# Diffusion backbone on one core: paired first up-projection tiles, a joint last group of down-projection tiles, and modulation rows staged in dead buffers

### What is the reference?

```python
mod = (silu(cond) @ w_ada + b_ada)[:, None, :]           # 1024 x 6144 per layer
sh1, sc1, g1, sh2, sc2, g2 = split(mod, 6)
h = rmsnorm(x, norm1) * (1 + sc1) + sh1
proj = h @ w_in                                          # then four groups of attention/conv heads
x = x + g1 * (concat([y_a, y_b, y_c, y_d]) @ w_out)
h = rmsnorm(x, norm2) * (1 + sc2) + sh2
u = conv3(h @ w_up, conv_ff)                             # 1024 x 5632, width-3 depthwise
ua, ub = split(u, 2)
x = x + g2 * ((silu(ua) * ub) @ w_down)                  # 2816 x 1024
# after both layers: y = rmsnorm(x, final_norm)
```

### What does the change do?

- The first two up-projection items of each layer's MLP are multiplied together, tile of H by tile of H.
- The down-projection items of the last two pairs form one group behind the last up-projection items: each output tile sums both pairs in PSUM and DVE adds it, times the gate, straight to X. DN (pairs 0 to 8) is added to X before that, while the last pair is convolved. Squares for the next norm are summed between these additions.
- The 16 w_ada items at a layer's head no longer pass through RW. Layer 0 has ten buffers of its own for them; layer 1 has nine, laid over DN, CF and neighbouring space, filled once these are dead.
- W_hi and W_lo have three slots of 1024 columns (before: two of 1408), and the second w_in chunk (352 columns), before two items of four tiles of H, becomes four items of two.
- In the helper `three` the three products of one piece follow each other; before, the two pieces alternated.

```diff
...
-TOKEN_ITEMS = [(ch, k, n) for ch, n in ((0, 2), (1, 4), (2, 2)) for k in range(0, KT, n)]
+TOKEN_ITEMS = [(ch, k, 2) for ch in range(3) for k in range(0, KT, 2)]
...
-RAW, SPL = 3, 2
-RMAX = 4 * 352
+NATTADA = NADA - 8 * ADA_A
+NRAW = NATTADA + NW
+NAS = 10
+RAW, SPL = 3, 3
+RMAX = 1024
+NDM, NDN = 6 * (PAIRS - 2) + 6, 8 * (PAIRS - 2)
+NBS = 9
...
+        def staged(l, x):
+
+            if l == 0:
+                return AS0[:, x % NAS, :], as_in[x % NAS], 16 * (x // NAS + 1)
+            b_ = x % NBS
+            rows = BS_D[:, b_, :] if b_ < 2 else BS_C[:, b_ - 2, :] if b_ < 4 else BS_N[:, b_ - 4, :]
+            return rows, bs_in[b_], 16 * (x // NBS + 1)
...
+            def stage_ada(l, x):
+
+                slots = NBS if l else NAS
+                if x >= slots:
+                    sp.wait_ge(aw_used, l * (8 * ADA_A) + x - slots + 1)
+                rows, landed_, _ = staged(l, x)
+                sp.dma_start(rows, ada_src(l, x)).then_inc(landed_, 16)
...
+                if l == 0:
+                    vectors()
+                    for x in range(8 * ADA_A):
+                        stage_ada(0, x)
...
+                    if l and r == RAW - 1:
                         vectors()
-                    if r == 8 * ADA_A:
+                        for x in range(NBS, 8 * ADA_A):
+                            stage_ada(l, x)
...
+                if l + 1 < DEPTH:
+
+                    for x in range(NBS):
+                        if x == 2:
+                            sp.wait_ge(g_lo, (l + 1) * 22)
+                        if x == 4:
+                            sp.wait_ge(x_pre, (l + 1) * KT)
+                        stage_ada(l + 1, x)
...
-                    for out, piece in zip(outs, pieces(mov)):
-                        ins = mm(out, stat[:, w, cols:cols + P], piece, st, sp_)
+                for x, out in enumerate(outs):
+                    for stat, mov, st, sp_ in ((W_hi, mhi, first, False), (W_hi, mlo, False, False),
+                                               (W_lo, mhi, False, last)):
+                        ins = mm(out, stat[:, w, cols:cols + P], pieces(mov)[x], st, sp_)
...
-                pe.wait_ge(dn_add, l * (8 * PAIRS) + 8)
-                for a in range(8 * ADA_A):
-                    ada_item(l, a, a // 8)
-                    if a == 4:
-                        pe.wait_ge(vec_in, l * (16 * NVEC) + 16 * NVEC)
-                        tr(PS[:, 3, 0:70], VR[:, :])
-                        tr(PS[0:96, 3, 70:72], VQ[:, :])
-                        tr(PS[:, 3, 72:138], VF[:, 0, :])
-                        tr(PS[:, 3, 138:204], VF[:, 1, :]).then_inc(v_tr, 1)
-                    if a == 7:
+                def vector_rows():
+
+                    pe.wait_ge(vec_in, l * (16 * NVEC) + 16 * NVEC)
+                    tr(PS[:, 3, 0:70], VR[:, :])
+                    tr(PS[0:96, 3, 70:72], VQ[:, :])
+                    tr(PS[:, 3, 72:138], VF[:, 0, :])
+                    tr(PS[:, 3, 138:204], VF[:, 1, :]).then_inc(v_tr, 1)
+                if l == 0:
+                    vector_rows()
+                else:
+                    pe.wait_ge(x_fin, l * KT + 5)
+                for x in range(8 * ADA_A):
+                    rows, landed_, value = staged(l, x)
+                    pe.wait_ge(landed_, value)
+                    ada_products(x % 8, PS[:, x // 8, 0:256], rows, x % 8 == 0, x % 8 == 7).then_inc(aw_used, 1)
+                    if l and x == 2:
+                        pe.wait_ge(x_fin, l * KT + 6)
+                        vector_rows()
+                    if x == (5 if l else 8):
                         statistics(l * 2)
-                    if a == 9:
-                        ada_rows(l, 0, PS[:, 2, :]).then_inc(ada_tr, 1)
-                    if a == 11:
+                    if x == (9 if l else 11):
                         spread_roots(l * 2)
-                ada_rows(l, 1, PS[:, 4, :]).then_inc(ada_tr, 1)
-
+                    if x == 12:
+                        ada_rows(l * 6, PS[:, 2, :]).then_inc(ada_tr, 1)
+                ada_rows(l * 6 + 1, PS[:, 4, :]).then_inc(ada_tr, 1)
...
+                def first_items(s):
+
+                    pe.wait_ge(w_lo, l * NW + (RAW + s + 2))
+                    for k in range(KT):
+                        pe.wait_ge(h_lo, l * (2 * KT) + (KT + k + 1))
+                        for e in range(2):
+                            ins = three(halves(e), wslot(l, s + e), P * k, (H_hi[:, k, :], H_lo[:, k, :]),
+                                        k == 0, k == KT - 1)
+                            if k == KT - 1:
+                                ins.then_inc(w_used, 1)
+
+                def gated_products(t, slot, gslot, first, last):
+
+                    for kc in range(2):
+                        ins = three(halves(t), slot, 512 * kc + P * t, (G_hi[:, gslot, kc, :], G_lo[:, gslot, kc, :]),
+                                    first and kc == 0, last and kc == 1)
+                    return ins
...
+                first_items(s0)
+                for e in range(2, 4):
+                    up_item(e, wslot(l, s0 + e), l * NW + (RAW + s0 + e + 1), lambda p: None)
...
+                    if b_ == 1 and isinstance(m, int):
+                        return
...
                 pe.wait_ge(g_lo, l * 22 + 22)
-                for q in range(2):
-                    s = NW - 2 + q
-                    down_item(q, s % SPL, (PAIRS - 1) % 2, l * NW + (RAW + s + 1),
-                              lambda t: pe.wait_ge(dn_add, l * (8 * PAIRS) + (8 + 8 * (PAIRS - 1) - 4 + 4 * q + t + 1)))
-
-
-            pe.wait_ge(dn_add, 8 * PAIRS * DEPTH + 8)
+                for p in range(2):
+                    s = NW - 4 + p
+                    pe.wait_ge(w_lo, l * NW + (RAW + s + 1))
+                    for t in range(4):
+                        if p == 0:
+                            pe.wait_ge(up_ev, l * 44 + (40 + t + 1))
+                        ins = gated_products(t, wslot(l, s), (PAIRS - 2 + p) % 2, p == 0, p == 1)
+                        if p == 1 and t < 3:
+                            ins.then_inc(dn_mm, 1)
+                    ins.then_inc(w_used, 1)
+                pe.wait_ge(w_lo, l * NW + (RAW + NW))
+                for t in range(4):
+                    pe.wait_ge(x_fin, (l + 1) * KT + (t + 1))
+                    for p in range(2):
+                        ins = gated_products(t, wslot(l, NW - 2 + p), (PAIRS - 2 + p) % 2, p == 0, p == 1)
+                        if t == 3:
+                            ins.then_inc(w_used, 1)
+                    if t < 3:
+                        ins.then_inc(dn_mm, 1)
...
+            def add_products(b0, t, gate):
+
+                for cond, x0, bank, c0, c1 in ((0, 0, b0, 0, HALF), (0, HALF, b0 + 1, 0, NLAT - HALF),
+                                               (1, CTX0, b0 + 1, NLAT - HALF, NLAT + NCTX - HALF)):
+                    x = X[:, t, x0:x0 + c1 - c0]
+                    ins = v.scalar_tensor_tensor(x, PS[:, bank, c0:c1], MOD[:, gate + t, cond:cond + 1], x,
+                                                 ALU.mult, ALU.add)
+                return ins
...
-                for t in range(1, KT):
+                for t in range(KT - 1 if l else 1, KT):
...
+                    def add_i(q):
+                        if last:
+                            for t in range(4 * q, 4 * q + 4):
+                                if t == 0:
+                                    dve.wait_ge(dn_add, (l + 1) * NDN + 8)
+                                residual(l, t)
+                        else:
+                            down_add(q, l * NDM + i * 6 + (3 * q - 6), l * NW + m * 12 + (SPL + s0 + 6 * b_ + 5 + q),
+                                     l * NDN + i * 8 + 4 * q)
...
-                for q in range(2):
-                    down_add(q, l * (6 * PAIRS) + (6 * (PAIRS - 1) + 3 * q), l * NW + (SPL + NW - 1 + q),
-                             l * (8 * PAIRS) + (8 * PAIRS + 4 * q))
-                    for t in range(4 * q, 4 * q + 4):
-                        dve.wait_ge(dn_add, l * (8 * PAIRS) + (8 * PAIRS + t + 1))
-                        residual(l, t)
...
+                dve.wait_ge(x_pre, (l + 1) * KT)
+                for t in range(KT):
+                    q, t4 = divmod(t, 4)
+                    if t4 < 3:
+                        dve.wait_ge(dn_mm, l * NDM + (NDM - 6 + 3 * q + t4 + 1))
+                    else:
+                        dve.wait_ge(w_used, l * NW + (SPL + NW - 2 + 2 * q))
+                    add_products(2 * t4, t, 40).then_inc(x_fin, 1)
+                    if t >= 2:
+                        add_square(2 * (l + 1), t - 1)
...
```

More of the change, by code:

```diff
@@ L89, in halves_of, with ring, wslot @@
     return 4 if kind == "w" and NPROJ <= n < NPROJ + NOUT and n % 2 == 0 else 1
+def ring(l, r):
+    return (l * NRAW + r) % RAW
+def wslot(l, s):
+    return (l * NW + s) % SPL
 def landed(l, r):
-    return 16 * (l * sum(halves_of(x) for x in range(r % RAW, NRAW, RAW))
```

(140 more changed lines are left out.)

148 lines of the change are left out of this document (64 added, 84 removed).

### What did one profiled run look like?

How to read it: one execution, slowest core, us unless ns; L and a number is a source line. 1 busy time by engine, 2 the same in 40 slices (tenths; PEclk the granted TensorE clock), 3 DMA queues, 4 the chain that set the end, 5 groups by cost and what they waited for, 6 DMA issues and landing times.

```text
span 1823.2 us, 29958 instructions
## 1 busy us (share of the span) xinstructions
PE 1694.8 (93%) x11702; PEld 1519.8 (83%) x11702; DVE 1049.0 (58%) x1663; ACT 607.8 (33%) x1105; POOL 541.8 (30%) x293
## 2 busy tenths in 40 slices
PE   5899998997999999999879999899799999999994
PEld 3789555797999999999748965569699999999994
DVE  3346445236766666666732745441576666666666
ACT  1522544425322223232242234452432222222223
POOL 0344010132343333434124420112234333333430
PEclk7899999998999999999969999999899999999997
DMA  7422541121222222222362245301122222222211
GB/s 275 117 70 73 186 129 47 36 70 35 81 70 79 70 72 78 69 81 69 102 190 80 70 135 162 94 24 47 47 70 70 80 70 70 80 74 76 69 46 58
DMA packets 147653, 155.99 MB, mean 86 GB/s; under 512 B 8136, under 2 KB 118260, under 8 KB 147572
## 3 DMA queue, kind: packets, MB, share of 16 engines
q1 hardware_dynamic: 147572, 154.87, 27.5%
HBM read 151.54 MB, written 3.31 MB: 85 GB/s over the span
## 4 chain that ended last, share of the span: by engine, by line
PE 61%; issue 20%; POOL 8%; ACT 5%; DMA 3%; DVE 3%; POOLq 0%; ACTq 0%; DVEq 0%; SPq 0%
PE PS L1072 56%; POOL W_lo L779 8%; PE PS L1076 5%; DMA RW<-in_w_ada_dram 2%; ACT HF L853 2%; ACT PT L825 1%; DMA RW<-in_w_in_dram 1%; ACT PR L952 1%; ACT H_hi L825 0%; DVE DN L1813 0%; DMA XIN<-in_x_sample_dram 0%; ACT W_hi L825 0%; DVE RW L1731 0%; DVE H_lo L1530 0%; DVE XN L1523 0%
## 5 line engine op out<-in xcount | busy, mean ns | idle before, releaser
L779 POOL TENSOR_TENSOR W_lo<-RW,W_hi 128x1024 fp32r<-128x1024 f32 x180 | 481.5, 2675 | 986.4 <-ACT W_hi L825 986.4
L1072 PE MATMUL PS<-H_hi,W_hi 128*128 128x384 f32 x1856 | 429.5, 313 | 17.7 <-DVE H_lo L1530 13.4
L1072 PE MATMUL PS<-H_lo,W_hi 128*128 128x384 f32 x1856 | 428.2, 312 | 0.0
L1072 PE MATMUL PS<-H_hi,W_lo 128*128 128x384 f32 x1856 | 427.6, 312 | 0.0
L1072 PEld LDWEIGHTS PS<-H_hi,W_hi 128*128 128x128 f32 x1856 | 287.6, 190 | 22.9 <-issue 13.5
L1072 PEld LDWEIGHTS PS<-H_hi,W_lo 128*128 128x128 f32 x1856 | 289.1, 191 | 0.0
L1072 PEld LDWEIGHTS PS<-H_lo,W_hi 128*128 128x128 f32 x1856 | 288.9, 190 | 0.0
L825 ACT ACTIVATE W_hi<-RW 128x1024 fp32r<-128x1024 f32 x180 | 192.5, 1069 | 237.3 <-PE PS L1072 212.1
L1785 DVE TENSOR_SCALAR CF<-U,VT 128x644 f32<-128x644 f32 x88 | 49.0, 556 | 254.3 <-ACT U L825 254.0
L1790 DVE SCALAR_TENSOR_TENSOR CF<-U,VT,CF 128x644 f32<-128x644 f32 x88 | 183.9, 2090 | 12.0 <-DVE CF L1787 2.9
L1072 PE MATMUL PS<-G_hi,W_hi 128*128 128x384 f32 x704 | 161.5, 311 | 3.8 <-DVE G_lo L1800 3.8
(11 more groups left out here) (180 smaller groups left out, 1917.0 us busy)
## 6 DMA issues: line engine op xcount, KB each, us to landing
RW<-in_w_ada_dram SPq DMA_DIRECT2D x96, 512.0 KB, 4.1
RW<-in_w_up_dram SPq DMA_DIRECT2D x88, 512.0 KB, 3.7
RW<-in_w_down_dram SPq DMA_DIRECT2D x44, 512.0 KB, 3.5
RW<-in_w_in_dram SPq DMA_DIRECT2D x28, 512.0 KB, 3.7
RW<-in_w_out_dram SPq DMA_DIRECT2D x32, 128.0 KB, 2.9
RW<-in_w_out_dram SPq DMA_DIRECT2D x8, 512.0 KB, 4.2
RW<-in_w_in_dram SPq DMA_DIRECT2D x4, 704.0 KB, 5.9
out_dram<-OUT SPq DMA_DIRECT2D x5, 512.0 KB, 4.3
```

What stands on the lines that cost most here:

```text
L779: nc.gpsimd.tensor_tensor(W_lo[:, slot, 0:width], RW[:, raw, 0:width], W_hi[:, slot, 0:width].bitcast(F32), ALU.subtract).then_inc(w_lo, 1)
L1072: return nc.tensor.matmul(out, lhsT, rhs, start=start, stop=stop, skip_group_check=True)
```

### What were the times without the change?

| | |
|---|---|
| time, median of 3 runs | 1823.89 us (1822.62 to 1824.08) |
| the profiled execution: its own time | 1825.15 us |
| the profiled execution: span in the trace | 1823.2 us |
| granted TensorE clock, mean | 0.961 |
| TensorE (PE) busy | 1694.8 us, 93% |
| DVE, ACT, POOL busy | 1049.0, 607.8, 541.8 us |
| HBM read and written | 151.54 and 3.31 MB |
| PE's largest waits in all | w_ada loads 23.2, H_lo 20.3, SUM (norm) 19.9 us |

### Faster or slower?

Run time stayed within half a per cent, down by 0.31%.

| | before | after |
|---|---|---|
| median, timed side by side, 13 runs each | 1824.34 us | 1818.5 us (1815.29 to 1821.03) |
| ratio after/before | | 0.9969, 95% interval 0.9961 to 0.9978 |
| profiled execution: its own time, span | 1825.15, 1823.2 us | 1815.29, 1813.5 us |
| granted TensorE clock, mean | 0.961 | 0.969 |

The change is faster by 0.31%, 5.8 us; 11.2 were forecast. The traces differ by 9.7 us: the profiled execution of after is the lowest of its 13, that of before 0.8 us above its median. Stretches are compared by the traces, kernels by medians and ratios. Each kernel of an experiment was timed side by side with the kernel before, which took 1823.77 to 1824.34 us; ratios are to it.

The account below looks back on a forecast made before the run. The prediction took TensorE to bound the MLP, with gains only at the edges: -9.6 - 4.5 - 2.4 + 5.3 = -11.2 us, so 1812.7 us, range 1804 to 1822; faster by over 0.2% was given 0.83.

Parts of the forecast that it names:

- MLP head: First two up items of each layer's MLP: sharing the wait for H tiles saves 4.8 us per layer, -9.6 in all.
- Start: Program start, w_ada loads: ten buffers remove the wait for three slots between 35 and 50 us, -4.5 us.
- The uncovered wait in front of the last down group: Last pair, each layer: TensorE waits for the last G_lo without two down items, 14.1 us, as cover.
- The 0.7 us more at low clock: Down matmuls behind the last G_lo: the longer TensorE pause costs about 0.7 us more at low clock.
- Layer boundary: Between layers: nine staged w_ada items and early squares repay +14.8; first projection matmul at about 935.5, not 937.94, -2.4 us.
- The strongest opposite case: Wait repaid at neither end, w_ada's last seven items setting +14.8 between layers: 1829.9 us; slower overall given 0.08.
- End of the kernel: After layer 1's MLP: only summing squares and DN additions are repaid, about 9.5 of 12 us, +5.3 us.
- the new order of the pieces: Inside the MLP: reordering keeps the number of matmuls and weight loads, so it was given no gain.

### Why was the prediction wrong in its size, and right in its direction?

The main cause of the 5.8 us: up to ten w_ada loads in flight at the start of the program in place of three. The first projection matmul came at 39.5 us in place of 51.8. With three buffers there again, all else as changed, it came at 51.3, and the kernel took 1829.5 us, 0.31% more than the old kernel (ratio 1.0031, interval 1.002 to 1.0042). Without this part the change would have been slower.

- **MLP head, forecast -9.6 us: the step that failed.** The forecast had the first two up items share the wait for H, 4.8 us per layer. Up to the end of the pair that is what happened: 16.3 us from its first matmul in place of 21.0. But it took the third item's weights as ready. ACT's program splits them only after it has evacuated the first product, which the pairing moves to the end of the pair, though slot and raw data were there long before (with the split put ahead of H, it was done some 20 us before the pair ended). TensorE waited 3.34 us for W_lo in each layer, and in layer 1 the 9.4 us behind that wait ran at clock 0.82. Over the up items the traces show -0.5 and +0.5 us. With the two items multiplied one by one again the kernel took 1818.52 us, the same as with the pair (1818.5). With ACT's split moved into its 3.3 us of idle time before the evacuation it took 1808.96 us, and the up items of both layers 7.9 us less than in the old kernel: there most of the forecast gain was.
- **Start, forecast -4.5 us: mis-sized, it was -12.3.** The forecast took the 298 GB/s of the first 20 us as what the DMA can move and priced only the slow window behind 35 us. The 298 was already held down by the three slots: with ten buffers the first 20 us moved 345 GB/s and the next 15 us 408, where before they moved 298 and 255. The Trainium skill, HBM Reference, "Specifications (TRN2)", gives about 425 GB/s for a core streaming alone. The 408 agrees with it.
- **The uncovered wait in front of the last down group: right.** Forecast was a wait for the last G_lo of two down items' length, some 14 us longer; TensorE waited 17.0 us where it had waited 1.9. The 0.7 us more at low clock that were added for the longer pause did not come: against 0.147 us a matmul, the down matmuls behind the wait took 1.8 us more in both kernels.
- **Layer boundary, forecast -2.4 us: right, -3.1.** The strongest opposite case was that the w_ada loads would not repay the wait. They did, with nine buffers; with three the first projection matmul of layer 1 came 80.5 us behind the last up item in place of 66.8, and the kernel took 1832.2 us. The early sums of squares alone do not repay the wait: with them and three buffers this stretch was still 10.6 us longer than in the old kernel (69.9).
- **End of the kernel, forecast +5.3 us: nearly right, +6.9** (8.1 up to the final norm's sums, 1.2 given back behind them).
- **What the joint last group costs in all.** With pair 9's down items back ahead of the wait, and only pair 10 added straight to X, the kernel took 1795.3 us (ratio 0.9843, interval 0.9825 to 0.9862), 23 us less than the changed kernel, and the wait for the last G_lo was 1.7 us. Against that kernel the joint group saves DVE eight tile additions to DN per layer, for which TensorE never waited in its trace, and pays with the work that covered DVE's last convolution. At the layer boundary the staged loads repay the wait, which hides this cost: the same buffers with the cover kept give the projections of layer 1 another 7.7 us.

That the total came as near as it did is luck: -9.6 that did not come stands against -7.8 at the start that was not forecast. With -0.7 at the boundary, +1.6 at the end and -1.2 in the projections and attention of both layers that makes the traces' -9.7 of the forecast -11.2.

The medians differ by only 5.8, as the trace of the changed kernel is its fastest execution. Its mean granted clock was 0.969, that of the three slowest (1820.9 to 1821.0 us) 0.964 to 0.966, though another at 0.969 took 1817.9 us. The low clock behind the W_lo wait may be part of this: from the third item to the end of the up items the same matmuls took 425.3 us with none, 426.8 in layer 1, and 428.0 in a trace where the 19.8 us behind the wait ran at 0.85. The rest stays open, as only the profiled executions can be looked into.

Open too is 0.9 us by which the up items behind the third took longer in layer 0 than before (425.3 against 424.45 us) with the clock at 1.00. The forecast gave the new order of the pieces nothing, as it keeps the number of matmuls. But the loss is spread over the whole MLP, and the kernel with the two items multiplied one by one has it too (2780 in 410 us):
```profile
453.00:863.00 410.00, 410.00 (x2784) 410.00 (x2783) 276.04 (x305) 117.12 (x178) 160.37 (x58) 1.00 0.25 74
```
```profile
440.00:850.00 410.00, 410.00 (x2780) 410.00 (x2779) 270.37 (x303) 114.64 (x178) 154.88 (x58) 1.00 0.25 75
```
The first line is before, the second after. So it is not the pairing. Whether it is the order of the pieces is not shown, as putting the old order back in `three` was not tried.

### What carries over to other kernels?

When an item is consumed earlier, follow the next item's whole chain (load, split, evacuation order in each engine's program) and not only its buffers: a third slot is of no use while the engine that fills it stands behind an evacuation. Before work is merged or moved behind a wait, ask which wait it covered; here two down items were worth more as cover than all that merging them saved. A DMA rate read from a stretch with few loads in flight is what those loads reached, not what the DMA can do: 298 GB/s with three slots here, 408 with ten.

### What did the runs show of the hardware?

- Loads of 512 KB on one queue: 281 to 298 GB/s in the first 20 us with three slots, 345 and then, from 20 to 35 us, 408 GB/s with up to ten in flight.
- POOL's W_lo subtraction stretched five small DVE instructions (DG) that started 0.07 us behind it from 1.07 to 3.14 us; the first of them took 2.36.
- A TensorE wait of 3.34 us was followed by full clock (1.00) in layer 0 of the changed kernel, by 0.82 over 9.4 us in layer 1 of the same execution, and by 0.85 over 19.8 us in layer 0 of the kernel with three buffers at the start, with the same instructions in the MLP. A wait that looks the same cost up to 2.7 us more or less behind it (428.0 against 425.3 us).
